# Expert rows weighted on TensorE, expert ranks reordered, and rows loaded back in order of use

**Profile.** How to read it: one execution, slowest core, us unless ns; L and a number is a source line. 1 busy time by engine, 2 the same in 40 slices (tenths; PEclk the granted TensorE clock), 3 DMA queues, 4 the chain that set the end, 5 groups by cost and what they waited for, 6 DMA issues and landing times.

```text
span 1348.5 us, 16594 instructions
## 1 busy us (share of the span) xinstructions
PE 1191.9 (88%) x6273; PEld 621.3 (46%) x6273; DVE 420.1 (31%) x881; ACT 263.7 (20%) x627; POOL 310.8 (23%) x331
## 2 busy tenths in 40 slices
PE   7999999999999899778877999997899899888880
PEld 6655675556544433333324754445644533333320
DVE  6732116634303611111116601034511711111115
ACT  3111117733203001000003121125302101100101
POOL 2351404412000111111003341366710101111102
PEclk9999999989999999888988999999999899988995
DMA  9322308589776599999958320605457689999965
GB/s 300 106 69 73 133 0 275 190 288 399 260 295 271 199 408 420 420 420 420 414 215 305 106 67 0 203 0 165 136 175 295 230 336 421 420 421 421 419 264 218
DMA packets 104929, 343.15 MB, mean 254 GB/s; under 512 B 22638, under 2 KB 41010, under 8 KB 81034
## 3 DMA queue, kind: packets, MB, share of 16 engines
q1 hardware_dynamic: 90216, 306.12, 59.4%
q0 software_dynamic: 14336, 35.80, 7.2%
q10 hardware_dynamic: 290, 0.08, 0.0%
HBM read 322.97 MB, written 33.67 MB: 264 GB/s over the span
## 4 chain that ended last, share of the span: by engine, by line
PE 58%; SPq 16%; DMA 9%; DVE 8%; issue 3%; POOL 3%; ACT 2%; PEldq 1%; PEld 0%; POOLq 0%; DVEq 0%; ACTq 0%
SPq L1367 10%; PE ps L1577 8%; PE ps L2217 7%; PE ps L614 6%; PE ps L1502 6%; SPq L1389 5%; DMA moe_gu<-in_moe_w_up 4%; PE ps L610 4%; PE ps L1595 3%; PE ps L2186 2%; PE ps L968 2%; DMA moe_wd<-in_moe_w_down 2%; PE ps L980 2%; PE ps L991 2%; PE ps L1012 2%
## 5 line engine op out<-in xcount | busy, mean ns | idle before, releaser
L1577 PE MATMUL ps<-moe_gu,rows 128*64 128x512 f32 x1024 | 246.2, 636 | 53.8 <-DMA moe_gu<-in_moe_w_up 51.1
L1577 PEld LDWEIGHTS ps<-moe_gu,rows 128*64 128x64 f32 x1024 | 80.9, 147 | 199.2 <-issue 191.8
L1461 POOL DMA_INDIRECT expert_rows<-turned,moe_row x32 | 32.1, 1002 | 390.2 <-ACT turned L1690 359.3
L1864 DVE TENSOR_TENSOR turned<-turned,ps 128x256 f32<-128x256 f32 x32 | 13.5, 421 | 304.7 <-ACT turned L1680 304.7
L1595 PE MATMUL ps<-moe_wd,moe_rowsel 128*64 128x512 f32 x352 | 80.4, 598 | 2.4 <-DMA moe_wd<-in_moe_w_down 1.4
L1680 ACT ACTIVATE turned<-ps 128x256 f32<-128x256 f32 x32 | 12.3, 383 | 301.9 <-PE ps L1577 301.9
L449 POOL TENSOR_TENSOR fox_arena<-fox_arena 128x512 f32<-128x512 f32 x32 | 44.6, 1412 | 64.0 <-PE ps L610 56.5
L614 PE MATMUL ps<-x,fox_arena 128*128 128x288 f32 x224 | 56.0, 406 | 0.0
L1454 POOL DMA_INDIRECT turned<-h_rows,moe_row x32 | 33.2, 1036 | 76.2 <-DVE moe_row L1823 42.9
L1869 DVE COPY turned<-ps 128x512 f32<-128x512 f32 x32 | 22.1, 692 | 85.9 <-PE ps L1595 85.9
L614 PEld LDWEIGHTS ps<-x,fox_arena 128*128 128x128 f32 x224 | 42.2, 190 | 11.3
(11 more groups left out here) (430 smaller groups left out, 1915.8 us busy)
## 6 DMA issues: line engine op xcount, KB each, us to landing
moe_gu<-in_moe_w_gate SPq DMA_DIRECT2D x56, 1024.0 KB, 22.4
moe_gu<-in_moe_w_up SPq DMA_DIRECT2D x56, 1024.0 KB, 24.2
moe_wd<-in_moe_w_down SPq DMA_DIRECT2D x44, 1024.0 KB, 24.4
rows<-in_moe_w_down SPq DMA_DIRECT2D x20, 1024.0 KB, 22.5
fox_arena<-in_cache_v POOLq DMA_DIRECT2D x32, 512.0 KB, 7.9
fox_arena<-in_fox_w_in SPq DMA_DIRECT2D x6, 2048.0 KB, 10.5
fox_arena<-in_cache_k SPq DMA_DIRECT2D x20, 512.0 KB, 7.6
moe_gu<-in_moe_w_gate SPq DMA_DIRECT2D x16, 512.0 KB, 10.6
```

The source lines that it names most:

```text
L1577: mm = pe.matmul(ps[h, 2 + p % 2, :].rearrange("s (k f) -> s k f", k=2), xT[:, c, h], gu[s][:, half, :, c, :], start=(c == 0), stop=(c == ...
```

**Timings so far.**

| What | us |
|---|---|
| Time, median of 3 runs (lowest to highest) | 1351.96 (1343.28 to 1353.19) |
| Time of the profiled execution | 1350.11 |
| Its span | 1348.5 |
| Busy: TensorE products / VectorE / ScalarE / GpSimd | 1191.9 / 420.1 / 263.7 / 310.8 |
| Products of the experts' gate and up weights, 1024 records | 246.2 |
| Products of the experts' down weights, 352 records | 80.4 |
| DMA traffic, mean over the span | 254 GB/s |

**Task.**

```python
g_sel = jnp.argmax(g_logits, axis=-1)
p_g = jnp.max(jax.nn.softmax(g_logits, axis=-1), axis=-1)
top_v, top_i = lax.top_k(e_in, MOE_TOP_K)                  # two experts of the chosen group
top_w = jax.nn.softmax(top_v, axis=-1) * p_g[:, None]      # the two shares of a token
...
act = jax.nn.silu(hg) * hu * gates[:, :, None].astype(hg.dtype)
y = jnp.einsum('nef,efd->nd', act, w_down)
...
xp = xp + hier_moe(rmsnorm(xp, norm_ffn[layer]), ...)
y_prompt = rmsnorm(xp, norm_final)
```

**Patch.** Five edits. The two shares of a tile's tokens are written onto the diagonal of a 128x128 matrix each (ten VectorE operations per layer, during the last expert tiles). TensorE multiplies these by the loaded rows and sums both in PSUM, and VectorE adds the sum to x in one pass. In both places the order of VectorE's work is changed to suit. Within an expert every second group of sixteen slots is filled backwards. In layer 0 the sample tile is loaded back third instead of last.

```diff
-    c["iota_slot"][:] = np.arange(SLOT)
+    for k in range(SLOT // 16):
+        ranks = np.arange(16 * k, 16 * k + 16)
+        c["iota_slot"][:, 16 * k:16 * k + 16] = ranks[::-1] if k % 2 else ranks
...
-                for n in range(NT):
+                for n in range(NT) if layer else (0, 1, L, 2, 3):
                     sp.dma_start(held[n][0:ROWS[n], :], y_dram[...]).then_inc(back_in[layer][n], 16)
...
+            def set_shares(dve):
+                dve.wait_ge(gu_done, STATIC - 2)
+                for j in range(2):
+                    for n in range(NT):
+                        dve.tensor_scalar(shares[layer][j][:, n * P:(n + 1) * P], ident, share[j][:, n:n + 1], None, ALU.mult).then_inc(shares_set, 1)
...
+                    if p == STATIC - 2:
+                        set_shares(dve)
...
-        def combine(dve, layer, n, j, combined, at):
+        def weigh_rows(pe, layer, n, slot):
             r = ROWS[n]
-            if j:
-                dve.wait_ge(combined, 2 * at + 1)
-            else:
-                dve.wait_ge(back_in[layer][n], 16)
-            dve.scalar_tensor_tensor(x[0:r, n, :], back[layer][n][0:r, j * D:(j + 1) * D], share[j][0:r, n:n + 1], x[0:r, n, :], ALU.mult, ALU.add
-                                     ).then_inc(combined, 1)
+            pe.wait_ge(back_in[layer][n], 16)
+            for part in range(2):
+                for j in range(2):
+                    mm = pe.matmul(ps2[0:r, slot, part * 512:(part + 1) * 512], shares[layer][j][0:r, n * P:n * P + r],
+                                   back[layer][n][0:r, j * D + part * 512:j * D + (part + 1) * 512], start=(j == 0), stop=(j == 1))
+            mm.then_inc(weighed, 1)
+
+        def add_weighed(dve, layer, n, slot, combined, at):
+            r = ROWS[n]
+            dve.wait_ge(weighed, NT * layer + at + 1)
+            dve.tensor_tensor(x[0:r, n, :], x[0:r, n, :], ps2[0:r, slot, :], ALU.add).then_inc(combined, 1)
...
+            def weigh_tile(pe, at):
+                if at >= 2:
+                    pe.wait_ge(combined, at - 1)
+                weigh_rows(pe, 0, ORDER[at], 2 + at % 2)
             def pe_(pe):
                 idle_products(pe, 7, 5)
-                for n in ORDER[0:3]:
-                    flip(pe, n)
-                    idle_products(pe, 1, 5)
+                weigh_tile(pe, 0)
+                weigh_tile(pe, 1)
+                weigh_tile(pe, 2)
+                flip(pe, ORDER[0])
+                weigh_tile(pe, 3)
+                flip(pe, ORDER[1])
+                weigh_tile(pe, 4)
+                flip(pe, ORDER[2])
...
+                pe.wait_ge(combined, 4)
                 gates_half(pe, 0)
                 flip(pe, ORDER[3])
                 pe.wait_ge(w_in[0], 16)
+                pe.wait_ge(combined, NT)
                 first_half(pe, 0, range(0, KC // 2))
...
             def dve_(dve):
                 dve.wait_ge(gl_in, 16)
-                for n in range(NT):
-                    combine(dve, 1, n, 0, combined, n)
-                    if n:
-                        mean(dve, n - 1)
-                    combine(dve, 1, n, 1, combined, n)
-                    if n:
-                        end(dve, n - 1)
+                add_weighed(dve, 1, 0, 0, combined, 0)
+                for n in range(1, NT):
+                    add_weighed(dve, 1, n, n % 4, combined, n)
+                    mean(dve, n - 1)
+                    if n >= 2:
+                        end(dve, n - 2)
+                end(dve, L - 1)
                 mean(dve, L)
                 end(dve, L)
+            def pe_(pe):
+                for n in range(NT):
+                    if n >= 4:
+                        pe.wait_ge(combined, n - 3)
+                    weigh_rows(pe, 1, n, n % 4)
```

More of the change, by code:

```diff
@@ L185, in trunk @@
         W0_AT = 2 * 8 * D - SB * NPAGE
-        back = []
+        back, shares, weighed = [], [], lasting("weighed")
         gl_in, last_gain = lasting("gl_in"), []
@@ L1332, in out_and_experts @@
             back.append(held)
+            diagonals = gu[1][:].rearrange("p h k c n -> p (h k c n)")[:, 3 * D:3 * D + 2 * NT * P].rearrange("p (j n) -> p j n", j=2)
+            shares.append([diagonals[:, j, :] for j in range(2)])
             last_gain.append(gu[1][:].rearrange("p h k c n -> p (h k c n)")[:, 2 * D:3 * D])
@@ L1349, in out_and_experts @@
             xt_done, xt_kept, gu_done, silu_done = sem(tag + "xt_done"), sem(tag + "xt_kept"), sem(tag + "gu_done"), sem(tag + "silu")
+            shares_set = sem(tag + "shares_set")
             a_ready, at_done, at_kept, y_done = sem(tag + "a_ready"), sem(tag + "at_done"), sem(tag + "at_kept"), sem(tag + "y_done")
@@ L2011, in sp_ @@
                 for at, n in enumerate(ORDER):
-                    sp.wait_ge(combined, 2 * (at + 1))
+                    sp.wait_ge(combined, at + 1)
                     sp.dma_start(x_dram[n * P:n * P + ROWS[n], :], x[0:ROWS[n], n, :]).then_inc(x_out, 16)
@@ L2046, in pool_ @@
                     pool_root(pool, at)
-                pool.wait_ge(combined, 2 * NT)
+                pool.wait_ge(combined, NT)
                 for unit in range(UNITS):
@@ L2333, in act_ @@
                     r = ROWS[n]
-                    act.wait_ge(combined, 2 * at + 2)
+                    act.wait_ge(combined, at + 1)
                     act.activation(rows[0:r, n, :], x[0:r, n, :], ACT.Square, accum_out=sq[0:r, n:n + 1]).then_inc(squared, 1)
@@ L2420, in keep, with add_rows @@
                                           gain.unsqueeze(2).unsqueeze(3).broadcast_to([P, KC, 2, HS]), ALU.mult).then_inc(gained, 1)
[L2422 to L2427, removed]
+                def add_rows(at):
+                    add_weighed(dve, 0, ORDER[at], 2 + at % 2, combined, at)
+                add_rows(0)
+                add_rows(1)
                 mean(0)
-                add_rows(2, 0)
+                add_rows(2)
                 mean(1)
-                add_rows(2, 1)
-                add_rows(3, 0)
+                keep(0)
+                add_rows(3)
                 mean(2)
-                keep(0)
-                add_rows(3, 1)
                 keep(1)
+                add_rows(4)
                 mean(3)
                 keep(2)
-                add_rows(4, 0)
-                add_rows(4, 1)
                 mean(4)
@@ L2522, in dve_ @@
                                           ALU.mult))
-                dve.wait_ge(combined, 2 * NT)
+                dve.wait_ge(combined, NT)
                 ch(dve.tensor_copy(C[:, :, :, MV].rearrange("p b c -> p (b c)"), ps[:, 7, 32:32 + SB * MPAIRS]))
@@ L3053, in act_ @@
                 for n, r in enumerate(ROWS):
-                    act.wait_ge(combined, 2 * n + 2)
+                    act.wait_ge(combined, n + 1)
                     act.activation(rows[0:r, n, :], x[0:r, n, :], ACT.Square, accum_out=sq[0:r, n:n + 1]).then_inc(squared, 1)
@@ L3070, in dve_ @@
                 dve.wait_ge(gl_in, 16)
-                for n in range(NT):
-                    combine(dve, 1, n, 0, combined, n)
-                    if n:
-                        mean(dve, n - 1)
-                    combine(dve, 1, n, 1, combined, n)
-                    if n:
-                        end(dve, n - 1)
+                add_weighed(dve, 1, 0, 0, combined, 0)
[5 more added lines that the diff above has]
+                end(dve, L - 1)
                 mean(dve, L)
                 end(dve, L)
-            phases.append(dict(sp=sp_, pool=pool_, act=act_, dve=dve_, clears="act"))
+            def pe_(pe):
[3 more added lines that the diff above has]
+                    weigh_rows(pe, 1, n, n % 4)
+            phases.append(dict(sp=sp_, pool=pool_, pe=pe_, act=act_, dve=dve_, clears="act"))
             fin.close()
```

**Forecast.** The prediction took weight loads to pace the expert loops, with the two returns adding directly. First return +3.5 us, end +3 us and ranks -8 us gave about -2 us, so 1349 us, range 1339 to 1358 us.

**After the run.** The edit cost 0.74% of the run time.

The changed kernel takes 1360.12 us (median of 13 runs, 1355.85 to 1368.58) against 1350.92 us (13 runs, 1343.28 to 1354.76) before: ratio 1.0074, 95% interval 1.0056 to 1.0092, so 10 us slower, between 7.6 and 12.4 us (the interval times 1350.92). The profiled execution took 1355.85 us, its span is 1354.2 us.

A forecast was written before the change was run, and what follows sets the result against it.

The forecast's parts named there:

- the reordered ranks: Expert loops: reversing every second sixteen evens the DMA engines' load, 4 us a layer, -8 us in all.
- First return: Expert rows coming back in layer 0: five tiles and three flips end at about 733.6 us, +3.5 us.
- Its two halves: First return: loading the 64-row tile third removes VectorE's wait until 717.21 us; TensorE products cost 3.45 us a tile.
- The price of a product: Both returns: each 128x512 TensorE product takes 0.86 us, so four products take 3.45 us a tile.
- The end: Return after layer 1: five tiles 17.3 + 3.0 us from idle, last steps some 4.5, ending near 1348.2 us, +3 us.
- The diagonals hide: Expert loops: setting the diagonals hides behind weight loads.
- The other side: Whole kernel: if the lag is not the rows' doing, the sum is +6.5 us, 1358 us.

**Why the prediction was wrong.**

The change made the kernel 10 us slower (7.6 to 12.4), and the forecast was 2 us faster. The main cause of the slowdown is that the weighted sum of the expert rows lies on the serial path at both places where the rows come back, and TensorE is slower there than VectorE was. The first return, from the issue of the loads back in layer 0 to the mLSTM product that waits for them, grew by 3.96 us; the end, from the issue in layer 1 to the last instruction, by 3.93 us. Two kernels that differ only in which engine weights and sums the rows, with the sample tile loaded third and plain ranks in both, took 1362.21 us with TensorE and 1346.09 us with VectorE. Of these 16.1 us the first return shows 11.7 and the end 3.7. In the change itself the new order of the loads hid 7.2 us of that. Some 2 of the 10 us lie outside both places and are not assigned.

- **The step that failed: the reordered ranks, put at 4 us a layer.** The forecast took the late landing of the last weight load, at a time when the DMA engines were on the mean only 0.37 busy, for the work of unevenly spread expert rows. With the ranks reordered alone the kernel took 1351.65 us against 1352.67 (ratio 0.9994, 0.9967 to 1.0021), the two expert layers 640.1 us against 640.4, and the last load still landed 21.2 us after its issue. So the term of -8 us measured between -4.5 and +2.8 us (that interval times 1352.67). Its size had no row either: in the kernel before, the wait that this landing ended was 1.42 us, and it was TensorE's only wait for down weights in either layer. That the DMA engines were little busy on the mean was seen; that the rows make the load late was assumed. What makes it late wasn't tried and stays open.
- **First return, forecast +3.5 us: measured +3.96.** That it came near is in part luck, as errors offset each other. The products of the five tiles were through 30.4 us after the issue of the loads where 32.6 were forecast: the unused products ahead of them ended 0.8 us sooner, and two turns of tiles lie ahead of the fifth tile's products, not three. The forecast set that end against the end of VectorE's additions and left out the addition of 1.22 us that still follows. And behind the last addition the return took 35.9 us where it took 34.5: ScalarE squared the last tile 1.8 us after its addition, behind the scaling of another tile, where it began at once before; that this wait is what costs the 1.4 us is not shown.
- **Its two halves were larger than the sum shows.** A tile's four products took 3.45 us, as reckoned from other products of the kernel. But loading the sample tile third gave 7.2 us when done alone (63.53 to 56.30 us), and with the loads in that order TensorE's sum cost 11.2 us (56.30 to 67.49). Without the seven unused products ahead of them, the sums started 6.2 us earlier and the return was 3.4 us shorter (64.09 us), so the late start is a part of it.
- **The price of a product.** The Trainium skill says in "FP8 and Floating Point Precision", section TensorE Precision Notes, that a true float32 product takes four passes through the array. By that, 4 x 512 columns at 2.4 GHz are an estimated 0.853 us; this trace agrees with 0.86 us (two records of 0.43).
- **The end, forecast +3 us: measured +3.93.** TensorE needed 19.54 us from idle, where 20.3 were forecast. The last addition, square, root and scaling took 6.2 us (1344.61 to 1350.80), where 4.5 were forecast. What was missed is VectorE's order: between the last addition and the last scaling stood two other scalings instead of one and the mean of the tile before, and from the end of that addition to the end of the last scaling it took 4.98 us (1345.82 to 1350.80) where it took 3.71 before (1341.28 to 1344.99). With the means and scalings moved ahead the end shrank by 1.5 us, to 32.46.
- **A queue in order.** The Trainium skill says in "TensorE: Matmul & The Clock Gate", section "Architectural detail: the array is 16× 32×32, not 1× 128×128", that VectorE's queue is strictly first in, first out. The trace agrees: the last tile's mean began at 1348.72 us, only when the scaling ahead of it, from 1347.52 us, was nearly done, though the square that it needs was there at 1347.01 us.
- **The diagonals hide: right.** In layer 0 the ten operations took 2.07 us while TensorE multiplied, and expert layer 0 took 319.33 us against 318.81. In layer 1 three kernels with them took 321.5 to 321.8 us against 321.6, the changed kernel itself 324.6.
- **The other side.** The forecast named +6.5 us, 1358 us, for the case that the lag isn't the rows' doing. The ranks did nothing, and 1358 us lay near the 1360 measured: the two returns made up 7.9 us of it where 6.5 were forecast.

That TensorE's products set the pace at the end is shown up to a bound. With half of them, the second expert's row left out, the end took 30.64 us, 3.3 less, and then the fourth tile's load and TensorE's low clock were what it waited for.

**What to carry to other kernels.**

Moving work to another engine pays only where the wait that ends last belongs to the engine that is relieved; on a serial return what counts is the latency of one tile, and here four float32 products (3.45 us, more from idle) and an addition of 1.22 us replaced two VectorE passes of 1.28 us. Change one thing at a time: the reordered loads alone made this kernel faster (ratio 0.9962, 0.9937 to 0.9988), and the sum on TensorE covered that up. DMA engines that are on the mean little busy while a load is still out don't show why it is late; read first how long anyone waits for that load (1.42 us here), and a run with the remedy alone shows whether it helps.

**What the runs showed of the hardware that was not expected.**

- The granted clock of TensorE fell after a gap of 1.09 us in one run (0.84 and 0.82 in two stretches of 5 us, so partly at the lower of its two levels, 1.2 of 2.4 GHz) and not after a gap of 1.15 us at the same place in another, where it stayed at 1.00. The products behind it took 1.97 and 2.96 us instead of 1.16 and 2.11, 1.7 us on this path without any change of their work.
- Code that was the same in all eight kernels, the stretch up to the first product of the mixer's output, took 374.8 to 386.5 us. In the profile before, one stretch of 40 us of it had a granted clock of 0.87, and in the changed kernel's the same stretch had 1.00.
- The last weight load of the second expert layer took 21.2 us while the DMA engines' mean share fell to 0.37 and 0.16, and with the ranks reordered 21.2 us too, at 0.33 and 0.14. TensorE waited only 1.4 us for it.
- The Trainium skill gives in "DMA: Bandwidth & Descriptors", section "The descriptor swizzle", the engine of a partition for a transfer of 1 MiB to 128 partitions: groups of four partitions go to one engine. If the indirect transfers went by it, a group of sixteen slots would lie on four engines, and filling it backwards would only exchange these four among themselves; no run here shows single engines.
